# Feed-forward products as three products of rounded parts, with low parts from GpSimd and the modulation sums in blocks of their own

## The chip, the core and the metric

The kernel runs on one core of one Trainium2 chip. It is a hand-written program for the core's engines: TensorE (matmul and the load of its stationary operand), VectorE, ScalarE, GpSimd, and SyncE (SP), which issues the DMAs. Each engine runs its own instruction list in order, and semaphores order them against each other. The metric is the time of one execution on the device in microseconds. Before the change it is 2593.17 us (median of 3 runs, 2592.19 to 2593.20).

## What is computed

Two transformer blocks on 256 tokens of width 1024, in float32. The first has three kinds of self attention, a cross attention and a gated feed-forward layer. The second is a stack of two layers with a modulation of their inputs by a condition vector `c`, and a large expert layer after each mixer. Cut to what the change touches:

```python
# first block, at its end
h = _rmsnorm(x, norm_ffn[l])
gate, up = jnp.split(h @ w_gu[l], 2, axis=-1)      # 1024 -> 2 x 2816
x = x + (jax.nn.silu(gate) * up) @ w_down[l]       # 2816 -> 1024
...
# second block: six modulation vectors of 1024 for each of its two layers
mod = jax.nn.silu(c) @ ada_w[l] + ada_b[l]         # as the kernel computes it
```

The last line is written as the kernel before computes it: `ada_w` is 1024 x 6144 for each layer, the sums go to the tile `MOD`, 96 columns of 128 values.

## The kernel before

Activations lie with tokens on partitions in `X` (two blocks `b` of 128 tokens) and, turned by TensorE, with the width on partitions in `HT` (8 tiles `k` of 128, 256 tokens). Weights come in chunks of up to 4096 columns of 128 partitions (2 MB) in the order of the list `STREAM` (`_plan`, line 75). They go round a ring of three slots. `load` (line 1829) issues chunk i when chunk i-3 has been released by its last reader. SP issues all DMAs in the order of its list, so a load that waits holds back everything behind it.

`_plan` puts one chunk `("ada", l, j)` of the modulation weights behind each of 24 chunks from `("wo", 0)` on. VectorE takes such a chunk in `modulation()` (line 1289): four sums over 1024 products each (line 1300), then the bias. These calls stand at chosen places of VectorE's list: one ahead of self attention (1378), one ahead of the gains of `cross` and one behind them (1385, 1387), one behind cross attention (1390), one for each `gu` chunk (1401), six ahead of the adds of `down` (1404), and three in the even block (1685). `ada` chunks live in the same ring as the weights.

The feed-forward layer has 11 chunks `("gu", i)`, each with 256 columns of gate and 256 of up, and 6 chunks `("down", c)`, the last a half. For `gu`, `turned` (line 497) makes two tiles in PSUM per chunk, each of two halves over 8 tiles `k`: 32 products of 128x256. ScalarE puts silu of the gate tile into `silu_g`, VectorE multiplies it with the up tile into `act_t` (1397). For `down`, 88 products of 128x512 add up in four tiles of PSUM (line 649), and VectorE adds them to `X` (`add_to_x`, 1211).

The form with rounded parts is already there in two places: in the expert loop, and in the second layer's mixer for the chunks `("od", 1)` to `("od", 5)`. There a value w is split into high = round(w) and low = w - high, both written as `float32r`, and `in_parts` (line 466) makes three products, high*high, high*low, low*high. Of a weight chunk the high part is made by ScalarE (`high_part`, 898) into one of two buffers `w_high`, and the low part by VectorE (`low_part`, 1202) in place in the ring. `high_part` waits until the chunk two before it has been read. `split_ht` (1196) makes the parts of `HT` in two VectorE instructions.

GpSimd has one kind of work: one of every four columns of the one-hot matrices in the expert layers (line 1818).

## Time and profile before

| | us |
|---|---|
| median of 3 runs | 2593.17 |
| the profiled execution | 2588.24 |
| its span, first to last instruction | 2586.4 |

| engine | busy us | share of the span |
|---|---|---|
| TensorE, matmul | 2431.6 | 94% |
| TensorE, weight load | 2042.3 | 79% |
| VectorE | 1826.4 | 71% |
| ScalarE | 445.8 | 17% |
| GpSimd | 177.3 | 7% |

The mean granted clock of TensorE was 0.976 of full speed. The profile gives busy times of each engine, the chain of waits that ended last, groups of instructions by line, windows and timelines. A wait of one engine for another costs time only if it lies on that chain. An f32 product is recorded as two matmuls. A matmul's own duration is longer than its distance from the next, since they are pipelined; the distance is what a stream of them costs.

### The profile page before, as it was taken

To read this page: it belongs to the slowest core of one execution; us is meant where nothing else is said; L and a number is where in the kernel's file an instruction comes from. 1 tells how busy PE (TensorE), PEld (TensorE's weight loads), DVE (VectorE), ACT (ScalarE), POOL (GpSimd) and SP (SyncE) were. 2 spreads that over 40 slices of the span, in tenths; PEclk is the share of its full clock that TensorE was granted. 3 is DMA by queue.
4 is the path that set the end of the run, shared out by engine and by line. 5 is a ranking of instruction groups with operands and counts; after the bars stand their busy time and mean duration, and the time that the engine had idled before them with its cause. 6 is when DMAs were issued, how large, how long until landed. Compare 5 with 4: busy or idle time off the path is not lost.

```text
span 2586.4 us, 36542 instructions
## 1 busy us (share of the span) xinstructions
PE 2431.6 (94%) x13322; PEld 2042.3 (79%) x13322; DVE 1826.4 (71%) x3944; ACT 445.8 (17%) x921; POOL 177.3 (7%) x132
## 2 busy tenths in 40 slices
PE   8987999889999999999999988789999999999998
PEld 6655786355789789999999967478987999999997
DVE  2324334443979888888888865468998888888887
ACT  2322000011124310000000044311333000000001
POOL 0000000000048000000000000000850000000000
PEclk9988999999999999999999999899999999999999
DMA  5414678763231545555555553014125555555553
GB/s 213 160 43 153 251 279 308 304 233 111 88 109 42 177 165 184 189 187 186 186 187 187 186 200 124 33 66 155 66 73 178 190 184 189 184 189 186 187 184 133
DMA packets 87353, 429.93 MB, mean 166 GB/s; under 512 B 10080, under 2 KB 10720, under 8 KB 77152
## 3 DMA queue, kind: packets, MB, share of 16 engines
q1 hardware_dynamic: 87264, 428.75, 46.7%
q8 instruction: 55, 0.90, 0.1%
q14 instruction: 34, 0.28, 0.0%
HBM read 427.66 MB, written 1.05 MB: 166 GB/s over the span
## 4 chain that ended last, share of the span: by engine, by line
PE 81%; DVE 13%; DMA 3%; ACT 2%; issue 1%; DVEq 0%; ACTq 0%; PEldq 0%
PE ps L469 51%; PE ps L506 11%; PE ps L493 6%; DVE HN L1530 4%; PE ps L684 4%; DVE HN L1528 3%; PE ps L649 3%; DMA ring<-in_stream 2%; PE ps L536 1%; DVE ring L1300 1%; PE ps L554 1%; PE ps L518 1%; PE ps L671 1%; ACT arena L882 1%; ACT arena L912 1%
## 5 line engine op out<-in xcount | busy, mean ns | idle before, releaser
L469 PE MATMUL ps<-ring_rounded,HN_rounded 128*128 128x512 f32 x3072 | 742.1, 392 | 8.5 <-DVE ring_rounded L1548 5.1
L469 PEld LDWEIGHTS ps<-ring_rounded,HN_rounded 128*128 128x128 f32 x3072 | 560.8, 188 | 127.1 <-issue 15.6
L469 PE MATMUL ps<-ring_rounded 128*128 128x256 f32 x3264 | 619.4, 283 | 0.0
L1548 DVE TENSOR_TENSOR ring_rounded<-ring,ring_rounded 128x1024 fp32r<-128x1024 f32 x460 | 561.6, 1222 | 19.8 <-ACT ring_rounded L1040 12.7
L469 PEld LDWEIGHTS ps<-ring_rounded 128*128 128x128 f32 x3264 | 522.3, 191 | 7.9
L469 PE MATMUL ps<-HT_rounded,ring_rounded 128*128 128x256 f32 x1632 | 461.8, 283 | 0.0
L1544 DVE CAST ring_rounded<-ring 128x1024 fp32r<-128x1024 f32 x406 | 280.1, 690 | 162.4 <-DMA ring<-in_experts_u 160.9
L506 PE MATMUL ps<-HT,ring 128*128 128x256 f32 x1472 | 331.1, 386 | 12.2 <-DVE HT L1184 5.7
L506 PEld LDWEIGHTS ps<-HT,ring 128*128 128x128 f32 x1472 | 283.4, 194 | 55.3 <-issue 10.3
L469 PEld LDWEIGHTS ps<-HT_rounded,ring_rounded 128*128 128x128 f32 x1632 | 312.5, 191 | 7.9
L1818 POOL TENSOR_SCALAR HN<-iota,slots_t 128x128 f32<-128x128 f32 x128 | 177.1, 1387 | 1738.5 <-DVEq L1520 1703.1
L1050 ACT ACTIVATE HN<-ps 128x256 f32<-128x256 f32 x204 | 78.5, 385 | 1061.2 <-PE ps L469 1061.2
L684 PE MATMUL ps<-HT,ring 128*128 128x256 f32 x832 | 201.8, 380 | 3.7 <-DVE slots_t L1518 2.4
L1300 DVE CUSTOM_DVE_ANT_0 ring<-ring,arena 128x1024 f32<-128x1024 f32 x96 | 111.9, 1222 | 77.6 <-DMA ring<-in_stream 74.9
L684 PEld LDWEIGHTS ps<-HT,ring 128*128 128x128 f32 x832 | 148.0, 191 | 19.2 <-issue 2.8
L882 ACT ACTIVATE arena<-ps 128x512 f32<-128x512 f32 (+4 forms) x136 | 77.7, 581 | 479.7 <-PE ps L506 321.4
L493 PE MATMUL ps<-ring,HT 128*128 128x512 f32 (+3 forms) x384 | 151.9, 555 | 0.0
L710 PEld LDWEIGHTS ps<-HN 128*128 128x128 f32 x1024 | 129.2, 191 | 17.9 <-issue 7.4
L710 PE MATMUL ps<-HN 128*128 128x128 f32 x1024 | 138.6, 278 | 1.4 <-DVE arena L1540 1.3
L1637 DVE TENSOR_TENSOR HN<-HN,arena 128x256 f32<-128x256 f32 x204 | 129.8, 636 | 12.2 <-ACT HN L1050 11.4
L493 PEld LDWEIGHTS ps<-ring,HT 128*128 128x128 f32 x384 | 73.5, 193 | 74.2 <-issue 71.9
L1530 DVE TENSOR_SCALAR HN<-iota,slots_t 128x128 f32<-128x128 f32 x384 | 116.6, 372 | 0.0
(207 smaller groups left out, 1760.5 us busy)
## 6 DMA issues: line engine op xcount, KB each, us to landing
ring<-in_stream SPq DMA_DIRECT2D x69, 2048.0 KB, 8.4
ring<-in_experts_u SPq DMA_DIRECT2D x256, 512.0 KB, 4.4
ring<-in_experts_v SPq DMA_DIRECT2D x256, 512.0 KB, 3.6
ring<-in_stream SPq DMA_DIRECT2D x2, 1024.0 KB, 8.1
arena<-in_keys SPq DMA_DIRECT2D x2, 1024.0 KB, 14.0
ring<-in_stream SPq DMA_DIRECT2D x1, 1664.0 KB, 8.2
ring<-in_stream SPq DMA_DIRECT2D x1, 1040.0 KB, 19.5
X<-in_x SPq DMA_DIRECT2D x1, 1024.0 KB, 4.9
```

What stands on the lines that cost most here:

```text
L469: mm = pe.matmul(out_, p, q, start=(first and i == 0), stop=(last and i == 2))
L493: mm = pe.matmul(t[:, 0:n], src[:, k, b * P:(b + 1) * P], w[:, k, :], start=(k == 0), stop=(k == nk - 1))
L506: mm = pe.matmul(t[:, j * T:(j + 1) * T], w[:, k, i * 256 + j * P:i * 256 + (j + 1) * P], src[:, k, :], start=(k == 0), stop=(k == KT - 1))
L684: mm = pe.matmul(ps[:, 4 + n % 2, 0:T], pre_u[:, n % P_SLOTS, k * P:(k + 1) * P], HT[:, k, :], start=(k == 0), stop=(k == KT - 1))
L710: mm = pe.matmul(ps[:, 6 + u, t * P:(t + 1) * P], hot[:, u, 1, t, :], hot[:, u, 0, t, :], start=True, stop=True)
L882: ins = act.activation(dst, t if src is None else src(t), func)
L1300: step(dve.tensor_tensor_reduce(out=w[:, n], in0=w[:, n], in1=c_row, scale=1.0, scalar=0.0, op0=ALU.mult, op1=ALU.add, accum_out=MOD[:, at ...
L1530: ins = dve.tensor_scalar(hot[:, u, 1, t, :], iota, slots_t[:, 1, at_ + t:at_ + t + 1], slots_t[:, 2, at_ + t:at_ + t + 1], ALU.is_equal, ...
L1544: return dve.tensor_copy(dst, src)
L1548: return dve.tensor_tensor(dst, src, h.bitcast(F32), ALU.subtract)
L1637: dve.tensor_tensor(act_e[:, j % 2], act_e[:, j % 2], g, ALU.mult).then_inc(sem("split_steps"), 1)
L1818: pool.tensor_scalar(hot[:, g % 2, 1, GROUP - 1, :], iota, slots_t[:, 1, t:t + 1], slots_t[:, 2, t:t + 1], ALU.is_equal, ALU.mult).then_in ...
```

## The change

Both feed-forward matrices go over to three products of rounded parts (`turned_in_parts` for `gu`, `in_parts` inside the loop for `down`). Their 17 chunks join `IN_PARTS`: ScalarE makes their high parts, GpSimd their low parts in place in the ring. VectorE splits the activations: h by quarters (`split_ht`), and the gated activations of each chunk into `act_high` and `act_low` by a cast and a subtract behind the multiplication.

The modulation weights leave the stream and the ring. They come as 96 blocks of 1024 columns (512 KB) into three buffers of their own (seven from block 64 on), one sum a block. SP fetches them behind the chunks named in `BLOCKS_BEHIND`, each when the block before it in its buffer has been read. VectorE takes them at other places and in other numbers: none ahead of self attention, 6 behind the gains of `cross`, 5 behind cross attention, 3 for each `gu` chunk, 20 ahead of the adds of `down`, then 14, 4 and 14 in the even block. The silu of `c` moves on ScalarE behind the roots of `cross`.

```diff
-IN_PARTS = [("od", i) for i in range(1, 6)]
+IN_PARTS = [("gu", i) for i in range(FT // 2)] + [("down", i) for i in range(6)] + [("od", i) for i in range(1, 6)]
+ADA_BLOCKS = 96
+BLOCKS_BEHIND = {("wcq",): 3, ("gu", 0): 6, ("gu", 1): 5, ("ev", 0): 4, ("ev", 1): 3, ("pool",): 11, ("evs",): 7, ("evo", 1): 11}
+BLOCKS_BEHIND |= {name: 3 for name in [("gu", i) for i in range(3, 11)] + [("down", 0), ("down", 1)]}
+BLOCKS_BEHIND |= {("down", i): 4 for i in range(2, 6)}
+BLOCKS_A = 64
+BUFFER = [b % 3 if b < BLOCKS_A else (b - BLOCKS_A) % 7 for b in range(ADA_BLOCKS)]
...
+            def turned_in_parts(name, ht_ready=None):
+                w = parts(name)
+                for i in range(2):
+                    t = claim((name, i))
+                    for j in range(2):
+                        for k in range(KT):
+                            if ht_ready is not None and i == j == k % 2 == 0:
+                                pe.wait_ge(sem("ht_parts"), ht_ready + k // 2 + 1)
+                            c = slice(i * 256 + j * P, i * 256 + (j + 1) * P)
+                            mm = in_parts(t[:, j * T:(j + 1) * T], [p[:, k, c] for p in w], [h[:, k, :] for h in ht_parts], k == 0, k == KT - 1)
+                    released[name] = publish(mm, (name, i))
...
-            pe.wait_ge(sem("act_ready"), FT // 2)
...
+                pe.wait_ge(sem("act_ready"), (4 * c + nk) // 2)
...
+            act.wait_ge(sem("c_loaded"), 16)
+            act.activation(c_row, c_row, ACT.Silu).then_inc(sem("c_row"), 1)
+            high_part(("gu", 0))
             load_table(ACT.Exp)
...
+            high_part(("gu", 1))
             root("ffn", "wco")
             for i in range(FT // 2):
...
                 act.sem_inc(sem("silu"), 1)
+                high_part(IN_PARTS[i + 2])
+            for c in range(2, 6):
+                high_part(("down", c))
...
-                step(dve.tensor_copy(ht_parts[0], HT))
-                settle()
-                dve.tensor_tensor(ht_parts[1], HT, ht_parts[0].bitcast(F32), ALU.subtract).then_inc(sem("ht_parts"), 1)
+                quarter = [slice(2 * q, 2 * q + 2) for q in range(4)]
+                step(dve.tensor_copy(ht_parts[0][:, quarter[0]], HT[:, quarter[0]]))
+                for q in range(4):
+                    if q < 3:
+                        step(dve.tensor_copy(ht_parts[0][:, quarter[q + 1]], HT[:, quarter[q + 1]]))
+                        settle(1)
+                    else:
+                        settle()
+                    k = quarter[q]
+                    dve.tensor_tensor(ht_parts[1][:, k], HT[:, k], ht_parts[0][:, k].bitcast(F32), ALU.subtract).then_inc(sem("ht_parts"), 1)
...
+            def modulation(n):
+                for b in range(ada_done[0], ada_done[0] + n):
+                    dve.wait_ge(sem(f"ada_block{BUFFER[b]}_arrived"), 16 * (BUFFER[:b].count(BUFFER[b]) + 1))
+                    if b == 0:
+                        dve.wait_ge(sem("c_row"), 1)
+                    x = ada_block[BUFFER[b]]
+                    dve.tensor_tensor_reduce(out=x, in0=x, in1=c_row, scale=1.0, scalar=0.0, op0=ALU.mult, op1=ALU.add,
+                                             accum_out=MOD[:, b:b + 1]).then_inc(sem("ada_block_read"), 1)
+                ada_done[0] += n
...
-            modulation()
             attention(ATT["self"])
...
-            modulation()
             gain("cross", HT, col("norm_cross"))
-            modulation()
+            modulation(6)
             attention(ATT["cross"])
             dve.sem_inc(sem("cross_out"), 1)
-            modulation()
+            modulation(5)
...
+            split_ht()
             for i in range(FT // 2):
...
-                dve.sem_inc(sem("act_ready"), 1)
-                modulation()
+                pair = slice(2 * i, 2 * i + 2)
+                step(dve.tensor_copy(act_high[:, pair], act_f[:, i % 2]))
+                settle()
+                dve.tensor_tensor(act_low[:, pair], act_f[:, i % 2], act_high[:, pair].bitcast(F32), ALU.subtract).then_inc(sem("act_ready"), 1)
+                modulation(3)
             diagonal("end1", diag_f, col("final_norm"), factor=-0.5)
-            for c in range(6):
-                modulation()
+            for c in range(5):
+                modulation(4)
+            add_ada_bias(0)
...
         def _(pool):
+            for name in IN_PARTS[:split_no["od", 1]]:
+                pool.wait_ge(sem("weights_high"), split_no[name] + 1)
+                pool.tensor_tensor(weights_low(name), weights(name), weights_high(name).bitcast(F32), ALU.subtract).then_inc(sem("weights_low"), 1)
...
+            def fetch_block():
+                b = fetched[0]
+                if b == 0:
+                    sp.wait_ge(sem("stored"), STORED["cv"])
+                if BUFFER[b] in BUFFER[:b]:
+                    sp.wait_ge(sem("ada_block_read"), max(a for a in range(b) if BUFFER[a] == BUFFER[b]) + 1)
+                sp.dma_start(ada_block[BUFFER[b]], d["ada"][b]).then_inc(sem(f"ada_block{BUFFER[b]}_arrived"), 16)
+                fetched[0] += 1
...
                 load(i)
+                for _ in range(BLOCKS_BEHIND.get(name, 0)):
+                    fetch_block()
```

## Rows read from the trace of the kernel before

**Rows 1.** The page: busy times by engine; the chain that ended last, by engine.

```profile
PE 2431.6 (94%) x13322; PEld 2042.3 (79%) x13322; DVE 1826.4 (71%) x3944; ACT 445.8 (17%) x921; POOL 177.3 (7%) x132
...
PE 81%; DVE 13%; DMA 3%; ACT 2%; issue 1%; DVEq 0%; ACTq 0%; PEldq 0%
```

**Rows 2.** TensorE's timeline, feed-forward stage: start us, length us, instruction, [idle before].

```profile
269.23 28.48 PE L506 MATMUL ps<-HT,ring 128*128 128x256 f32 x128
...
370.61 27.89 PE L506 MATMUL ps<-HT,ring 128*128 128x256 f32 x128 [0.52 <-DMA ring<-in_stream]
...
428.20 69.02 PE L649 MATMUL ps<-ring,arena 128*128 128x512 f32 x160 [0.91 <-DVEq L1400]
...
498.84 7.03 PE L649 MATMUL ps<-ring,arena 128*128 128x512 f32 x16
```

**Rows 3.** The chain in order of time: start us, length us, engine and line.

```profile
203.76 1.14 DVE ring L1300
...
210.59 16.66 PE ps L506 x64
...
505.57 1.23 DVE ring L1300
...
511.06 0.69 DVE X L1218
```

**Rows 4.** TensorE's timeline where three products are made: expert loop, then odd block.

```profile
2401.11 0.28 PE L469 MATMUL ps<-ring_rounded 128*128 128x256 f32 x1
...
2403.98 2.91 PE L469 MATMUL ps<-ring_rounded,HN_rounded 128*128 128x512 f32 x12
...
1567.70 0.40 PE L469 MATMUL ps<-ring_rounded,parts 128*128 128x512 f32 x1
...
1568.40 0.40 PE L469 MATMUL ps<-ring_rounded,parts 128*128 128x512 f32 x1
```

**Rows 5.** Single lines, odd block: duration ns least/median/most, first and last start us.

```profile
L905 ACT ACTIVATE parts<-ring x5: 3613/3619/3622, 1515.7 to 1561.2; 128x4096 fp32r<-128x4096 f32 x5
...
L1205 DVE TENSOR_TENSOR ring_rounded<-ring,parts x5: 4416/4424/4425, 1522.3 to 1564.8; 128x4096 fp32r<-128x4096 f32 x5
...
L1198 DVE CAST parts<-HT x1: 1227/1227/1227, 1514.8 to 1514.8; 128x2048 fp32r<-128x2048 f32 x1
...
L469 PE MATMUL ps<-parts x160: 392/395/468, 1526.8 to 1582.6; 128*128 128x512 f32 x160
```

**Rows 6.** GpSimd and VectorE side by side: two single lines, then timelines.

```profile
L1818 POOL TENSOR_SCALAR HN<-iota,slots_t x128: 1322/1380/2473, 739.3 to 1914.7; 128x128 f32<-128x128 f32 x128
...
L1528 DVE TENSOR_TENSOR HN<-iota,slots_t x128: 673/684/694, 739.3 to 1914.8; 128x512 f32<-128x512 f32 x128
...
841.75 2.47 POOL L1818 TENSOR_SCALAR HN<-iota,slots_t 128x128 f32<-128x128 f32 x1 [0.42 <-PE ps L710]
...
841.66 1.21 DVE L1548 TENSOR_TENSOR ring_rounded<-ring,ring_rounded 128x1024 fp32r<-128x1024 f32 x1
842.79 0.68 DVE L1528 TENSOR_TENSOR HN<-iota,slots_t 128x512 f32<-128x512 f32 x1
...
1912.21 2.47 POOL L1818 TENSOR_SCALAR HN<-iota,slots_t 128x128 f32<-128x128 f32 x1 [0.42 <-PE ps L710]
```

**Rows 7.** A window (busy us by engine, clock, DMA share, GB/s); two timeline rows.

```profile
210.00:227.00 17.00, 16.41 (x64) 13.91 (x64) 5.88 (x11) 0.60 (x1) 0.00 (x0) 0.83 0.26 109
...
203.82 1.09 PE L518 MATMUL ps<-ident,HN 128*128 128x128 f32 x8 [3.54 <-DVE HN L1165]
...
269.24 0.69 DVE L1184 TENSOR_TENSOR HT<-ps,cols 128x512 f32<-128x512 f32 x1 [0.16 <-PE ps L518]
```

**Rows 8.** Two windows (last columns clock, DMA share, GB/s); DMA issues, 260 to 520.

```profile
370.61:398.50 27.89, 27.89 (x128) 24.24 (x128) 10.64 (x20) 1.19 (x2) 0.00 (x0) 1.00 0.82 301
...
560.00:575.00 15.00, 13.17 (x50) 8.29 (x49) 9.59 (x19) 2.69 (x5) 0.00 (x0) 1.00 0.92 359
...
ring<-in_stream SPq DMA_DIRECT2D x35, 2048.0 KB, 8.5
```

More of the change, by code:

```diff
@@ L75, in _plan @@
 def _plan():
-    ada = [("ada", l, j) for l in range(2) for j in range(12)]
-    order = [("win", i) for i in range(5)] + [("mla",), ("ck",), ("cv",)]
-    for name in [("wo", 0), ("wo", 1), ("wcq",), ("wco",)] + [("gu", i) for i in range(FT // 2)] + [("down", i) for i in range(6)]:
-        order += [name, ada.pop(0)]
-    for name in [("ev", 0), ("ev", 1), ("ev", 2)]:
-        order += [name, ada.pop(0)]
-    order += [("evs",), ("evo", 0), ("evo", 1)] + [("pq", 0, i) for i in range(4)]
+    order = [("win", i) for i in range(5)] + [("mla",), ("ck",), ("cv",), ("wo", 0), ("wo", 1), ("wcq",), ("wco",)]
+    order += [("gu", i) for i in range(FT // 2)] + [("down", i) for i in range(6)]
+    order += [("ev", 0), ("ev", 1), ("ev", 2), ("evs",), ("evo", 0), ("evo", 1)] + [("pq", 0, i) for i in range(4)]
     order += [("od", i) for i in range(6)] + [("odo", 0), ("odo", 1)] + [("pq", 1, i) for i in range(4)]
@@ L203, in program @@
         mem = r3(one.take(2 * D), NB)
-        c_row = mem[:, 1, :]
+        ada_at = parts_at + 3 * SLOT
+        ada_block = [arena[:, ada_at + i * D:ada_at + (i + 1) * D] for i in range(3)]
+        c_row = arena[:, ada_at + 3 * D:ada_at + 4 * D]
+        one.take(ada_at + 4 * D - one.at)
         cross_k = r3(one.take(4 * T), 4)
@@ L208, in program @@
         cross_o = r3(cqk.rearrange("p a b -> p (a b)"), NB)
-        ffn = Region(start_reuse)
-        act_t = r3(ffn.take(FT * T), FT)
+        ffn = Region()
+        ffn.take(2 * FT * T)
+        act_high, act_low = [r3(act_parts_r[:, i * FT * T:(i + 1) * FT * T], FT) for i in range(2)]
         silu_g = r3(ffn.take(2 * 512), 2)
         diag_f = ffn.take(D)
+        assert ffn.at <= parts_at
+        act_f = cross_k.rearrange("p (n a) t -> p n a t", n=2)
         two = Region()
@@ L224, in program @@
         bn = two.take(2 * 8)
-        two.at = parts_at + 3 * SLOT
         pool_mat = two.take(2 * 4 * T).rearrange("p (s g t) -> p s g t", s=2, g=4)
         tri_2 = two.take(P)
+        ada_block = list(ada_block) + [two.take(D) for _ in range(4)]
+        assert two.at <= parts_at
         three = Region()
@@ L648, in _ @@
                         for half in range(2):
[L649 to L650 removed]
+                            mm = in_parts(down[2 * b + half], [a[:, kt, b * P:(b + 1) * P] for a in (act_high, act_low)],
+                                          [p[:, k, half * 512:(half + 1) * 512] for p in w], kt == 0, kt == FT - 1)
                             if kt == FT - 1:
@@ L1683, in _ @@
             gain("mix_0", HT, g, mod(0, 0))
-            for i in range(3):
-                modulation()
+            modulation(14)
             diagonal("b_s", diag_2, col("b_s"), 4)
@@ L1916, in _ @@
                 if name == ("evs",):
+                    for _ in range(BLOCKS_BEHIND[("pool",)]):
+                        fetch_block()
                     load_keys(0)
```

59 lines of the change are left out of this document (22 added, 37 removed).

## The prediction

> **What bounds the kernel now.** I read the page's busy times and its chain first [rows 1]: TensorE is busy 94% of the span and carries 81% of the chain that ended last. So a saving has to come from TensorE's instructions or from a place where TensorE waits. The chain names both kinds in the stretch that the change touches, from the cross attention to the end of the first block. The timeline of TensorE gives the feed-forward stage [rows 2]: it starts at 269.23 us, its first part (`w_gu`) runs until the second (`w_down`) starts at 428.20, and that ends at 498.84 + 7.03 = 505.87. Start to end is 236.6 us: 159.0 for the 11 `gu` chunks, 77.7 for `down` with its `spread`. The idle times in brackets are short, and where they name the ring's transfer they are short, as 0.52 us at 370.61. The stage is bound by the products themselves.
>
> The chain in order of time [rows 3] shows two places where TensorE waits for VectorE's modulation sums (L1300). Before `wcq`, four sums from 203.76 on stand ahead of the gains, so that the products begin at 210.59. At the stage's end the last four sums start at 505.57, when the products are over, and the residual add (L1218) starts only at 511.06.
>
> **The products.** An f32 product is recorded as two matmuls. In steady running 128 records of 128x256 take 27.89 us [rows 2], 0.218 each, 0.436 for a product. There are 11 x 32 = 352 of them: 153.4 us. For `down`, 160 records of 128x512 take 69.02, 0.431 each, 0.863 for a product, 88 products, 75.9 us. The kernel already has the new form elsewhere. In the expert loop eight triples of 128x256 run from 2401.11 to 2403.98 [rows 4]: 2.87 / 24 = 0.120 each, 0.359 for a triple. In the odd block one triple of 128x512 follows the other after 0.70 us [rows 4]. So `gu` costs 352 x 0.359 = 126.4 us (11.5 a chunk) and `down` 88 x 0.70 = 61.6 (11.2 a chunk, 5.6 for the last); with the spread's 2.0, 190.0. TensorE alone would save 236.6 - 190.0 = 46.6 us. The f32 stretch ran at a granted clock of 1.00 [rows 8], so no slow clock flatters the ratio.
>
> **What feeds them.** Each chunk of 4096 columns now needs a rounded high part from ScalarE, 3.62 us [rows 5], and a low part. VectorE makes such a low part in 4.42 us [rows 5]; the change gives it to GpSimd. No row shows a subtract there: its only operation takes 1.38 us for 128 columns [rows 6]. The bounds are 4.4 us (VectorE's row) and 44 us (32 times the GpSimd row, if none of it were fixed cost). An operation so small is mostly fixed cost, so I stay near the lower row and take twice VectorE's, P = 8.85. The Trainium skill (GPSIMD Engine Reference, 3.1 Elementwise) has 4497 ns against VectorE's 2293 for a two-input f32 operation of 2048 columns, a ratio of 1.96, which by that page would be 8.7 us as an estimate; no row here shows it.
>
> There are two buffers for high parts. The high part of chunk i+2 can start only when TensorE has finished chunk i, and behind it comes the low part. So two chunks take at least 3.8 + P + 11.5 = 24.2 us with the semaphores (23.9 in `down`), 12.1 each: longer than TensorE's 11.5. Only if P is under about 7.7 does it hide.
>
> **Where GpSimd and VectorE meet.** The trace shows that they are not independent [rows 6]. The GpSimd operation has a median of 1.38 us and a longest of 2.47. The long one starts at 841.75 beside a VectorE subtract of 1024 columns with both inputs in SBUF (841.66 to 842.87), behind which another two-input operation follows at once, to 843.47. The second layer has such a stretched GpSimd operation at the same place of its program, from 1912.21. Beside the two-input operation of 512 columns alone, which goes with every one of the 128 (0.68 us each), the median isn't stretched. It looks as if GpSimd stood still until VectorE's run of two-input operations ended. What VectorE does when GpSimd came first no row shows: its cost is bounded by nothing and by a wait of P for each low part. The Trainium skill (SBUF — State Buffer, Who interferes with whom) says the pair of ports that both use is an exclusive lock for a whole instruction; the stretched row agrees, with 1.09 us over the median. By that rule the low part and VectorE's two-input work are done in turns.
>
> I take the turns as the likeliest. VectorE's share a `gu` chunk is a cast of 512 (about 0.4: a quarter of the 1.23 for 2048 is 0.31, and part of that is fixed [rows 5]), a subtract of 512 (0.68 [rows 6]) and three sums at a pitch of 1.15 [rows 3]: 4.7 us. With P that makes 13.6, and with handing over 13.7 us a chunk, more than 12.1. Counting from the stage's start, with the first two low parts ready: chunk 0 ends at 11.5, chunk 1 at 23.0; VectorE runs until 17.1, low part 2 until 26.0, chunk 2 until 37.5; eight more at 13.7 make 147.1. `down` starts at 149.3 and, with four sums and P for each chunk in turns (13.5 us), its five whole chunks end at 160.5, 175.3, 188.8, 202.3 and 215.8; the half one ends at 221.4 and the spread at 223.4. That saves 13.2 us instead of 46.6. If GpSimd waits for one VectorE instruction at most, the stage takes about 203, VectorE ends some 6 us behind, and it saves 27.
>
> **What lies around the stage.** Before `wcq` the sums now stand behind the gains. The gains need only the transposes, which end at 204.91 [rows 7], so TensorE starts one gain later, at about 205.9: 4.7 us. It ran `wcq` in 16.66 us where 64 records take 14.0 in steady running, at a granted clock of 0.83 behind its wait of 5.7 [rows 7]; the shorter wait should leave it like the start of the feed-forward stage, which lost 0.6. That gives 2.0 more, 6.7 together (bounds 4.7 to 7.3). At the end the adds no longer stand behind sums: 511.06 - 505.87 = 5.2 us, if the sums of blocks 60 to 63, whose transfers wait behind the chunk ('ev', 0), have arrived. That chunk is asked for 16.8 us ahead of the end, and 2 MB land in 8.5 [rows 8], so they should (bounds 0 and 5.2).
>
> New costs: the activations h are split in quarters ahead of `gu`. The last gain ends at 269.93 [rows 7], then come two casts and one subtract, so TensorE starts 2.5 us later, and for three quarters it waits 0.4 each, as a quarter takes VectorE 1.1 and TensorE 0.72; less the 0.6 that the start lost before, 3.0 us. The odd block uses the same quarters: 4 x 1.1 instead of 1.23 and about 2.3 (a little over half of the 4.42 for 4096 [rows 5]), 0.9 us, and there TensorE starts at 1526.8, the moment the first low part ends (1522.27 + 4.42) [rows 5]. It is paid in full.
>
> At nothing: the sums removed ahead of self attention lay beside the `cv` products, which ended later. The 32 blocks that move into the even block (14, 4, 14, at 1.15 us 16.1 at most) lie beside three `ev` chunks of 14 us each and two `evo` chunks; without that cover the last 14 would cost 16 us. SP's queue now holds each load behind block transfers, and those behind sums. The load of chunk i+4 waits for the sums of chunk i; they end about 7 us behind its products, and the load itself is due only after 11.5, so 4 us are left. ScalarE makes chunk 0's high part ahead of `cross_q`, hidden by 14 us of `wcq`; chunk 1's (3.6) is over before the first root of `ffn`. Five sums stand ahead of the `wco` adds; if low part 1 gets between them, the adds come 6 us late. I take 2 us (bounds 0 and 6).
>
> **The sum** for the turns: 13.2 + 6.7 + 5.2 - 3.0 - 0.9 - 2.0 = 19.2 us. With one instruction's wait it is 33. I take 21, close to the first, as GpSimd in the stretched row waited for two instructions. The profiled execution took 2588.24 us, which gives 2567. It lies 4.9 below the median of the runs (2593.17, from 2592.19 to 2593.2), so the median goes to 2572.
>
> **The rivals.** *No turns.* GpSimd and VectorE work side by side, as the median of the 128 GpSimd rows has it. Then two chunks take 24.2 us; the stage is 199, saves 37.5, and all together 45: 2548. For it speaks that the 128 two-input operations beside GpSimd stay within 0.67 and 0.69 us; against it the two stretched rows.
>
> *The low part is short* (under 7.7 us). TensorE is the bound, all 46.6 are kept, in all 54.6: 2539.
>
> *The transfers.* Before, the ring moved 301 GB/s [rows 8], 4.19 MB in 14 us. The `down` chunks with four blocks need the same bytes in 11.2. At 301 a `down` chunk takes 13.9 and a `gu` chunk (3.67 MB) 12.2: 211 us, 25 saved, 2560. Against it: 359 GB/s in another stretch [rows 8].
>
> *Slower: the low part is long.* The stage pays P in series in 14.5 low parts. The saving of 19.2 is gone at P = 8.85 + 19.2 / 14.5 = 10.2 us, and from there each microsecond costs 14.5: at P = 12 it is 2620. For it: GpSimd's row has a fixed cost of over 1 us. Against: 10.2 would be 2.3 times VectorE's time.
>
> That the three products are not cheaper can be left out: both sizes stand in rows.
>
> **How the numbers follow.** Turns 0.48 (2560 to 2590), no turns 0.22, short low part 0.08, transfers 0.07, long low part 0.15. The range leaves out the ends of the last and goes from 2537 to 2596; the likeliest case alone has 2560 to 2590. A measurement tells about 0.2% (5 us) from no change. All cases but the long low part are faster, save a tail of 0.08 of the turns with P near 10: faster 0.77, same 0.08, slower 0.15.
>
> **What would show it.** In the new trace: 24 matmuls of 128x256 in 2.87 us; GpSimd's subtract of 4096 near 8.9; `gu` chunks 13.7 us apart, with about 2 us in which TensorE waits for GpSimd; VectorE's casts and sums stretched to as much as 9 us, or idle, while GpSimd runs. Sums that keep 1.22 us beside GpSimd would refute the turns. Waits of `fetch_block` that hold a weight load would mean that the cover in SP's queue was misread.

## The result, and the profile after

| | before | after |
|---|---|---|
| time, median of 20 runs each, side by side | 2593.11 us (2588.93 to 2600.22) | 2587.09 us (2578.09 to 2590.17) |
| profiled execution | 2588.24 us | 2588.06 us |
| its span, granted clock | 2586.4 us, 0.976 | 2586.3 us, 0.967 |
| busy: TensorE, VectorE, GpSimd, ScalarE | 2431.6, 1826.4, 177.3, 445.8 us | 2406.8, 1980.7, 330.2, 506.1 us |

The ratio is 0.9974, with a 95% interval of 0.9966 to 0.9982. The change gains 6 us, where the prediction had 21. The profiled execution of before lay 4.9 us below the median that the prediction started from, and that of after lies 1.0 above its own. So their spans are equal to 0.1 us, and the 6 us can't be seen in them. What can be seen is where the steps went another way than forecast.

The page of after, first the busy times and the share of the chain by engine, as in [rows 1], then three groups of instructions (busy us, mean ns of one, idle before):

```profile
PE 2406.8 (93%) x13762; PEld 2065.3 (80%) x13762; DVE 1980.7 (77%) x3958; ACT 506.1 (20%) x938; POOL 330.2 (13%) x149
...
PE 74%; DVE 19%; DMA 2%; ACT 2%; issue 2%; DVEq 0%; ACTq 0%; PEldq 0%
...
L483 PE MATMUL ps<-parts 128*128 128x256 f32 (+1 forms) x864 | 186.3, 314 | 14.6 <-POOL ring_rounded L1853 12.1
...
L1853 POOL TENSOR_TENSOR ring_rounded<-ring,parts 128x4096 fp32r<-128x4096 f32 (+1 forms) x17 | 152.2, 8955 | 337.5 <-ACT parts L929 337.5
L1332 DVE CUSTOM_DVE_ANT_0 arena<-arena 128x1024 f32<-128x1024 f32 x96 | 173.4, 1845 | 28.2 <-DMA arena<-in_ada 26.8
```

VectorE's share of the chain rose from 13% to 19%, at TensorE's cost. GpSimd's low part takes 9.0 us, as assumed (8.85). But the same modulation sum, 1.22 us by itself, now has a mean of 1.85 over its 96 instances. VectorE's timeline after the first `gu` chunk shows why, with GpSimd's row beside it (start us, length us):

```profile
286.12 1.22 DVE L1332 CUSTOM_DVE_ANT_0 arena<-arena 128x1024 f32<-128x1024 f32 x1
287.26 10.03 DVE L1332 CUSTOM_DVE_ANT_0 arena<-arena 128x1024 f32<-128x1024 f32 x1
297.22 0.68 DVE L1431 TENSOR_TENSOR arena<-arena,ps 128x512 f32<-128x512 f32 x1
297.93 0.43 DVE L1434 CAST act_parts<-arena 128x512 fp32r<-128x512 f32 x1
298.39 9.47 DVE L1436 TENSOR_TENSOR act_parts<-arena,act_parts 128x512 fp32r<-128x512 f32 x1
...
286.88 9.32 POOL L1853 TENSOR_TENSOR ring_rounded<-ring,parts 128x4096 fp32r<-128x4096 f32 x1 [31.71 <-ACT parts L929]
298.31 9.01 POOL L1853 TENSOR_TENSOR ring_rounded<-ring,parts 128x4096 fp32r<-128x4096 f32 x1 [2.10 <-ACT parts L929]
...
422.73 8.94 POOL L1853 TENSOR_TENSOR ring_rounded<-ring,parts 128x4096 fp32r<-128x4096 f32 x1 [4.87 <-ACT parts L929]
436.08 9.96 POOL L1853 TENSOR_TENSOR ring_rounded<-ring,parts 128x4096 fp32r<-128x4096 f32 x1 [4.41 <-ACT parts L929]
460.66 8.85 POOL L1853 TENSOR_TENSOR ring_rounded<-ring,parts 128x4096 fp32r<-128x4096 f32 x1 [14.62 <-ACT parts L929]
```

The sum at 287.26 was next when GpSimd began at 286.88. It ends at 297.29, 1.1 us behind GpSimd (296.20), which is about its own length: it stood still until the low part was over. The subtract at 298.39 ends 0.54 us behind its low part. This is the direction of the exclusion that before had no row for: GpSimd first, VectorE waits. In the other direction GpSimd waits for little. Each low part starts 0.08 us behind its high part, and the longest (9.78, 9.96 and 10.04 us for about 9.0) waited inside for the one VectorE instruction that was running, 1.1 us at most.

In the `gu` phase the low parts start 13.7 us apart (eight steps from 313.28 to 422.73), and TensorE goes over to `down` at 418.57. That is 149.2 us after the stage's start at 269.39 (forecast 149.3). VectorE has no gap in these steps: from 283 to 434 us it waits for only one thing other than GpSimd, 0.5 us for a block. But what starts each low part is neither VectorE nor TensorE. ScalarE's high parts, a low part, and SyncE's queue:

```profile
349.44 3.62 ACT L929 ACTIVATE parts<-ring 128x4096 fp32r<-128x4096 f32 x1 [7.49 <-DMA ring<-in_stream]
363.43 3.64 ACT L929 ACTIVATE parts<-ring 128x4096 fp32r<-128x4096 f32 x1 [6.16 <-DMA ring<-in_stream]
...
353.14 9.02 POOL L1853 TENSOR_TENSOR ring_rounded<-ring,parts 128x4096 fp32r<-128x4096 f32 x1 [4.04 <-ACT parts L929]
...
350.82 2.62 SPq L1961 DMA_DIRECT2D arena<-in_ada  x3
353.48 0.43 SPq L1877 DMA_DIRECT2D ring<-in_stream  x1
```

The low part from 340.00 to 349.10 holds up VectorE's subtract, and with it the sums behind. The first sum then frees a block buffer, and the three fetches leave the queue from 350.82 on. The load behind them goes out at 353.48 and lands for the high part at 363.43, and the next low part but one starts at 367.14. This round is 27.1 us for two chunks. All eight high parts from 322.52 to 419.01 wait for their loads in this way.

In `down`, with four blocks to a chunk, the rhythm breaks: from 436.08 to 460.66 are 24.6 us. The rest of the profile says what happened. First TensorE's waits (timeline, in brackets), then ScalarE's high parts, then SyncE's queue:

```profile
446.09 0.50 PE L483 MATMUL ps<-parts,act_parts 128*128 128x512 f32 x1 [3.10 <-POOL ring_rounded L1853]
469.57 0.79 PE L483 MATMUL ps<-parts,act_parts 128*128 128x512 f32 x1 [12.22 <-POOL ring_rounded L1853]
...
432.37 3.63 ACT L929 ACTIVATE parts<-ring 128x4096 fp32r<-128x4096 f32 x1 [9.72 <-DMA ring<-in_stream]
456.97 3.62 ACT L929 ACTIVATE parts<-ring 128x4096 fp32r<-128x4096 f32 x1 [20.97 <-DMA ring<-in_stream]
...
433.86 13.63 SPq L1961 DMA_DIRECT2D arena<-in_ada  x4
447.53 0.43 SPq L1877 DMA_DIRECT2D ring<-in_stream  x1
448.31 11.46 SPq L1961 DMA_DIRECT2D arena<-in_ada  x4
459.82 0.43 SPq L1877 DMA_DIRECT2D ring<-in_stream  x1
```

TensorE waits for GpSimd (12.22 us), GpSimd for ScalarE (14.62), ScalarE for a weight load (20.97). That load left SyncE's queue only at 447.53. Four block fetches (L1961) stood ahead of it from 433.86 on, and a fetch waits until the sum three blocks back has freed its buffer. One of those sums was held up by the low part that started at 436.08:

```profile
437.47 9.66 DVE L1332 CUSTOM_DVE_ANT_0 arena<-arena 128x1024 f32<-128x1024 f32 x1 [0.21 <-DMA arena<-in_ada]
```

It ended at 447.13, the load went out at 447.53 and took until 456.97 to land. So a load waits for fetches, these for sums, these for a low part, and what waits for the load in the end is a later low part. The waits of SyncE, from 265 to 515 us (total, times, longest), put nearly all of it in one line, `gu` and `down` together:

```profile
SPq L1961 <- DVE MOD L1332: 199.2, 51, 10.9
```

TensorE's granted clock falls with its waits. Over the `gu` phase (269.4 to 420 us) it is 0.93, where before and experiment a have 1.00. Behind the wait of 12.22 us (0.76 from 469.5 to 481.7 us) it is at the lower of its two levels (1.2 GHz) at first: triples of 128x512 start 1.28 us apart (470.16, 471.44, 472.72, 474.00) until 475.28, and 0.69 apart from 475.99 on. By these pitches, as an estimate, this makes the products 2.6 us longer.

The end, again on VectorE's timeline; the adds (L1254) answer to 511.06 in [rows 3]:

```profile
494.72 1.23 DVE L1332 CUSTOM_DVE_ANT_0 arena<-arena 128x1024 f32<-128x1024 f32 x1 [1.17 <-DMA arena<-in_ada]
502.35 1.23 DVE L1332 CUSTOM_DVE_ANT_0 arena<-arena 128x1024 f32<-128x1024 f32 x1 [6.39 <-DMA arena<-in_ada]
507.07 1.23 DVE L1332 CUSTOM_DVE_ANT_0 arena<-arena 128x1024 f32<-128x1024 f32 x1 [1.06 <-DMA arena<-in_ada]
508.35 2.69 DVE L1254 TENSOR_TENSOR X<-X,ps 128x512 f32<-128x512 f32 x4
```

The last product ends at 501.36 + 0.40 = 501.8, and the adds wait for the last sums until 508.35. From there on both kernels need nearly the same: 2586.4 - 511.1 = 2075.3 us before, 2586.3 - 508.4 = 2077.9 after. In the profiled executions below this stretch takes 2073.5 to 2079.6 us, so the start of the adds is a good gauge for each experiment, to within these 6 us of the whole time.

### The profile page after: what moved, and what is told of

Same layout as the page of the kernel before. It is cut to its first block, busy times and chain, and to the rows that moved or that the text cites. A ratio compares the mean times of both kernels' runs of the same rounds, so it can differ in the third digit from the quotient of the medians.

```text
span 2586.3 us, 37527 instructions
## 1 busy us (share of the span) xinstructions
PE 2406.8 (93%) x13762; PEld 2065.3 (80%) x13762; DVE 1980.7 (77%) x3958; ACT 506.1 (20%) x938; POOL 330.2 (13%) x149
## 4 chain that ended last, share of the span: by engine, by line
PE 74%; DVE 19%; DMA 2%; ACT 2%; issue 2%; DVEq 0%; ACTq 0%; PEldq 0%
PE ps L483 52%; PE ps L533 7%; PE ps L520 6%; DVE arena L1332 4%; DVE HN L1567 4%; PE ps L708 4%; DVE HN L1565 3%; DMA arena<-in_ada 2%; DVE act_parts L1434 2%; DVE act_parts L1436 1%; PE ps L563 1%; PE ps L581 1%; PE ps L545 1%; PE ps L695 1%; ACT arena L936 1%
## 5 line engine op out<-in xcount | busy, mean ns | idle before, releaser
L1585 DVE TENSOR_TENSOR ring_rounded<-ring,ring_rounded 128x1024 fp32r<-128x1024 f32 x460 | 562.0, 1222 | 19.2 <-ACT ring_rounded L1069 12.2
L708 PE MATMUL ps<-HT,ring 128*128 128x256 f32 x832 | 201.8, 380 | 3.7 <-DVE slots_t L1555 2.4
L483 PE MATMUL ps<-parts 128*128 128x256 f32 (+1 forms) x864 | 186.3, 314 | 14.6 <-POOL ring_rounded L1853 12.1
L1853 POOL TENSOR_TENSOR ring_rounded<-ring,parts 128x4096 fp32r<-128x4096 f32 (+1 forms) x17 | 152.2, 8955 | 337.5 <-ACT parts L929 337.5
L1332 DVE CUSTOM_DVE_ANT_0 arena<-arena 128x1024 f32<-128x1024 f32 x96 | 173.4, 1845 | 28.2 <-DMA arena<-in_ada 26.8
L533 PE MATMUL ps<-HT,ring 128*128 128x256 f32 x768 | 179.0, 394 | 3.3 <-ACT HT L897 2.5
L533 PEld LDWEIGHTS ps<-HT,ring 128*128 128x128 f32 x768 | 151.2, 199 | 26.6 <-issue 4.9
L483 PEld LDWEIGHTS ps<-parts 128*128 128x128 f32 x864 | 146.0, 199 | 24.1 <-POOL ring_rounded L1853 13.6
L708 PEld LDWEIGHTS ps<-HT,ring 128*128 128x128 f32 x832 | 148.0, 191 | 19.2 <-issue 2.8
## 6 DMA issues: line engine op xcount, KB each, us to landing
arena<-in_keys SPq DMA_DIRECT2D x2, 1024.0 KB, 13.5
```

What stands on the lines that cost most here:

```text
L483: mm = pe.matmul(out_, p, q, start=(first and i == 0), stop=(last and i == 2))
L533: mm = pe.matmul(t[:, j * T:(j + 1) * T], w[:, k, i * 256 + j * P:i * 256 + (j + 1) * P], src[:, k, :], start=(k == 0), stop=(k == KT - 1))
L708: mm = pe.matmul(ps[:, 4 + n % 2, 0:T], pre_u[:, n % P_SLOTS, k * P:(k + 1) * P], HT[:, k, :], start=(k == 0), stop=(k == KT - 1))
L1332: dve.tensor_tensor_reduce(out=x, in0=x, in1=c_row, scale=1.0, scalar=0.0, op0=ALU.mult, op1=ALU.add, accum_out=MOD[:, b:b + 1]).then_inc( ...
L1585: return dve.tensor_tensor(dst, src, h.bitcast(F32), ALU.subtract)
L1853: pool.tensor_tensor(weights_low(name), weights(name), weights_high(name).bitcast(F32), ALU.subtract).then_inc(sem("weights_low"), 1)
```

## The experiments

Theory: the exclusion between GpSimd's low parts and VectorE's work on SBUF is behind the 13.7 us of a `gu` chunk; in `down` and at its end, the order in SyncE's queue and the three block buffers add waits that the prediction had at nothing. Rivals: GpSimd's 9.0 us behind load and high part are too long by themselves; transfers bound the stage; VectorE would be the bound in any case. All ratios are against the kernel before, run on the same chip.

### e: without the blocks 11 to 63

```
-BLOCKS_BEHIND |= {name: 3 for name in [("gu", i) for i in range(3, 11)] + [("down", 0), ("down", 1)]}
-BLOCKS_BEHIND |= {("down", i): 4 for i in range(2, 6)}
...
-                modulation(3)
...
-            for c in range(5):
-                modulation(4)
```

> The changed kernel without the modulation blocks 11 to 63 and their sums (the modulation is partly zero): of VectorE's work in the feed-forward stage the product, the cast and the subtraction of each chunk (about 1.8 us) remain beside GpSimd's low parts. Theory (the sums and their fetches make up the difference, the exclusion hits only what VectorE runs): a gate-and-up chunk takes 11.5 to 12.5 us instead of 13.8, the stage from its start to the additions about 200 us instead of 239, about 2550. Rival (GpSimd's 9.0 us behind a high part of 3.5 us and a load of 10 us bound a chunk by themselves): chunks stay at 13 us or more, about 2570.

2550.28 us, ratio 0.9839 (0.9823 to 0.9854). GpSimd's low parts, of which three stand here, and one of ScalarE's high parts:

```profile
323.11 9.03 POOL L1851 TENSOR_TENSOR ring_rounded<-ring,parts 128x4096 fp32r<-128x4096 f32 x1 [2.45 <-ACT parts L929]
336.22 9.00 POOL L1851 TENSOR_TENSOR ring_rounded<-ring,parts 128x4096 fp32r<-128x4096 f32 x1 [4.08 <-ACT parts L929]
347.70 9.02 POOL L1851 TENSOR_TENSOR ring_rounded<-ring,parts 128x4096 fp32r<-128x4096 f32 x1 [2.49 <-ACT parts L929]
...
344.00 3.62 ACT L929 ACTIVATE parts<-ring 128x4096 fp32r<-128x4096 f32 x1 [5.11 <-PE ps L483]
```

Two chunks take 24.6 us (323.11 to 347.70), 12.3 each. The prediction had 24.2 for the path over two high-part buffers. And that path it is: no high part of `gu` waits for a load here, each waits for TensorE. GpSimd alone costs 0.8 us a chunk over TensorE's 11.5; the sums, and the fetches and loads that wait for them, are the other 1.4. The rival falls.

### b: sums with one input

```
-                    dve.tensor_tensor_reduce(out=x, in0=x, in1=c_row, scale=1.0, scalar=0.0, op0=ALU.mult, op1=ALU.add,
-                                             accum_out=MOD[:, b:b + 1]).then_inc(sem("ada_block_read"), 1)
+                    dve.tensor_reduce(MOD[:, b:b + 1], x, AX, ALU.add).then_inc(sem("ada_block_read"), 1)
```

> The sums of the modulation blocks read one input instead of two (the multiplication by c is left out, so the modulation is not the reference's); everything else is as in the changed kernel, the low parts on GpSimd too. The operation is about as long by itself (1.2 us). Theory (two-input operations of VectorE wait for GpSimd's): the sums keep their 1.2 us beside a low part instead of a mean of 1.85, blocks come free earlier, the loads behind them go out earlier, and the down phase loses most of its waits; about 2560 to 2570. Rival (VectorE waits for GpSimd in any operation, or SyncE's queue is late for another reason): within 3 us of 2587.

2545.62 us, ratio 0.9828 (0.9813 to 0.9843), more than expected. Every block is still fetched and every sum still has its 1.2 us. VectorE's groups from 265 to 515 us, the sum and the cast in b, then both in after:

```profile
L1332 DVE TENSOR_REDUCE MOD<-arena 128x1 f32<-128x1024 f32 x71 | 83.6, 1215 | 29.5 <-DMA arena<-in_ada 28.8 <-DVE HT L1216 0.2
...
L1433 DVE CAST act_parts<-arena 128x512 fp32r<-128x512 f32 x11 | 6.6, 598 | 0.4
```

```profile
L1332 DVE CUSTOM_DVE_ANT_0 arena<-arena 128x1024 f32<-128x1024 f32 x53 | 107.7, 2072 | 19.4 <-DMA arena<-in_ada 19.4
L1434 DVE CAST act_parts<-arena 128x512 fp32r<-128x512 f32 x11 | 47.8, 4341 | 0.4
L1436 DVE TENSOR_TENSOR act_parts<-arena,act_parts 128x512 fp32r<-128x512 f32 x11 | 42.4, 3852 | 0.4
L1431 DVE TENSOR_TENSOR arena<-arena,ps 128x512 f32<-128x512 f32 x11 | 7.5, 681 | 11.5 <-PE ps L483 11.5
```

With one input a sum keeps its 1.22 us beside a low part. A `gu` chunk takes 12.3 us, as in e, and its high parts wait for TensorE again. So neither the number of sums nor the transfers made the 13.7 us, but what kind of operation a sum is. Sums that are not held up also free their buffers in time. Through which of the two the 13.7 come, VectorE's lost time itself or the late loads, e and b can't part, as both take the two away together. In after, three kinds wait: two inputs in SBUF (sum, subtract) and the cast from SBUF to SBUF, which has only one (4.34 us on average for 0.43). The product, with one of its inputs in PSUM, does not: in b one runs at 296.31 for 0.69 us, inside the low part from 288.58 to 297.55. The Trainium skill (SBUF — State Buffer, Who interferes with whom) has an exclusive lock on a pair of ports, held for a whole instruction, which a VectorE operation takes if it has two SBUF inputs or runs in a two-port mode. The trace agrees, with the 10.03 us of the sum at 287.26 and the 1.22 of b's; that the cast is in such a mode fits its 4.34, and no run here tells more of it.

### c: without the blocks of the down phase

```
-BLOCKS_BEHIND |= {("down", i): 4 for i in range(2, 6)}
...
-            for c in range(5):
-                modulation(4)
```

> The twenty modulation blocks 44 to 63 and their sums are left out (the modulation of layer 2 is partly zero), so that in the down phase SyncE's queue carries the weight loads alone. Theory (the down phase is long since its weight loads are held behind block fetches, which wait for sums, which wait for GpSimd): the chunks of the down phase follow at 11.5 to 12.5 us, the phase takes 66 to 75 us instead of 90, and the additions follow the last product at once; 16 to 24 us less, 2563 to 2571. Rival (only GpSimd's low parts and the exclusion set the pace of the phase, not the queue): 5 us less at most.

2565.36 us, ratio 0.9910 (0.9895 to 0.9925). The `gu` phase is nearly as in after (148.3 us, with its first `down` product at 418.2). SyncE's queue then holds loads alone:

```profile
422.33 58.56 SPq L1877 DMA_DIRECT2D ring<-in_stream  x6
```

The low parts of `down` start 11.0 to 13.5 us apart, the adds at 485.79 instead of 508.35: 22.6 us. That takes queue and sums away together. The next one leaves both in place, and h, on top of a, takes the queue alone.

### d: four block buffers

```
-BUFFER = [b % 3 if b < BLOCKS_A else (b - BLOCKS_A) % 7 for b in range(ADA_BLOCKS)]
+BUFFER = [b % 3 if b < BLOCKS_C else (0, 1, 2, 7)[(b - BLOCKS_C + 2) % 4] if b < BLOCKS_A else (b - BLOCKS_A) % 7 for b in range(ADA_BLOCKS)]
...
+        ada_block = list(ada_block) + [two.take(D) for _ in range(4)] + [cross_v.rearrange("p b n -> p (b n)")]
```

> From block 11 on the modulation blocks go round four buffers instead of three (the fourth is a tile that the stage does not use); nothing else is changed. A fetch then waits for the sum four blocks back. Theory (the queue behind the block fetches is what the down phase waits for): each group of four fetches waits for at most three sums of its own step less, the phase loses 5 to 10 us, about 2579. Rival (the pace is set by low parts and transfers): within 2 us of 2587.

2576.18 us, ratio 0.9950 (0.9936 to 0.9964). The adds start at 497.17, 11.2 us earlier, with GpSimd's work as in after. The same exclusion, one buffer more, and half of c's gain: the shallow buffers are a cost of their own. Of the 11.2 us, 2.3 come ahead of `down`, whose first product is at 416.27 instead of 418.57.

### a: low parts by VectorE

```
+                modulation(1)
+                low_part(IN_PARTS[i + 2])
+                modulation(2)
...
             for c in range(5):
+                if c < 4:
+                    low_part(("down", c + 2))
                 modulation(4)
...
-            for name in IN_PARTS[:split_no["od", 1]]:
-                pool.wait_ge(sem("weights_high"), split_no[name] + 1)
-                pool.tensor_tensor(weights_low(name), weights(name), weights_high(name).bitcast(F32), ALU.subtract).then_inc(sem("weights_low"), 1)
```

> VectorE makes the low parts in place of GpSimd: one more VectorE operation of 4096 columns (4.42 us by the rows of before) in each step of the feed-forward stage, and GpSimd is idle there. Theory (an operation with two inputs on either of VectorE and GpSimd holds up the other, and the stretched sums in turn hold up the block fetches and the weight loads behind them in SyncE's queue): VectorE has 9.7 us of work for each step of the gate-and-up phase against 11.5 us of TensorE, nothing is stretched, so the step falls from 13.8 us to 11.5 to 12.3, the down phase from 90 us to 66 to 75, and the kernel takes about 2547. Rival (the loads alone bound the stage, whatever the engines do): steps stay at 13.8 us and the time at about 2585. Rival (VectorE becomes the bound, since it has the most to do): about 2575.

2556.72 us, ratio 0.9876 (0.9861 to 0.9891), so more work on the busier engine gains 25 us against the changed kernel by the ratios, 30 by the medians. VectorE's low parts in `gu` and `down`:

```profile
339.94 4.43 DVE L1241 TENSOR_TENSOR ring_rounded<-ring,parts 128x4096 fp32r<-128x4096 f32 x1 [0.64 <-ACT parts L929]
351.36 4.43 DVE L1241 TENSOR_TENSOR ring_rounded<-ring,parts 128x4096 fp32r<-128x4096 f32 x1 [0.63 <-ACT parts L929]
362.80 4.43 DVE L1241 TENSOR_TENSOR ring_rounded<-ring,parts 128x4096 fp32r<-128x4096 f32 x1 [0.64 <-ACT parts L929]
...
427.30 4.43 DVE L1241 TENSOR_TENSOR ring_rounded<-ring,parts 128x4096 fp32r<-128x4096 f32 x1 [8.69 <-ACT parts L929]
445.00 4.43 DVE L1241 TENSOR_TENSOR ring_rounded<-ring,parts 128x4096 fp32r<-128x4096 f32 x1 [7.29 <-ACT parts L929]
```

A `gu` chunk takes 11.4 us, TensorE's own time, and TensorE is busy for the whole of 270 to 420 us. VectorE as the bound in any case is refuted with it. In `down` the queue's waits stay, with no GpSimd in the game: 8.7 and 7.3 us. The phase with its last sums takes 85.9 us (393.2 to 479.13) instead of the 66 to 75 expected, which is the 10 us by which 2547 was missed.

### h: a queue of its own for the blocks

```
+            for b in range(ADA_BLOCKS):
+                if b == BLOCKS_A:
+                    pool.wait_ge(sem("x_ready"), X_READY["end1"])
+                issue_block(pool, b)
```

This stands on top of a; `fetch_block` on SyncE's side is empty.

> Low parts by VectorE (as in a_low_on_vector), three block buffers, but all modulation blocks are fetched by GpSimd's queue, which has nothing else to do there; SyncE's queue holds weight loads alone. Theory (order in SyncE's queue is what holds the loads in the down phase): chunks of the down phase follow at 11.5 to 12.5 us, the additions start at 461 to 466 instead of 479.1, about 2541. Rival (transfers in flight or VectorE's work bound the phase, whatever the queue): within 3 us of a_low_on_vector's 2557. Rival (fetches issued by GpSimd cost VectorE or the transfers something): slower than a_low_on_vector.

2554.04 us, ratio 0.9842 (0.9826 to 0.9858): by its ratio 9 us below a, by the medians 3, and not the 16 that the theory had. The loads are in time now, and the last product ends at 459.2. But the adds start at 472.81:

```profile
461.69 1.23 DVE L1332 CUSTOM_DVE_ANT_0 arena<-arena 128x1024 f32<-128x1024 f32 x1 [5.88 <-DMA arena<-in_ada]
...
467.18 1.22 DVE L1332 CUSTOM_DVE_ANT_0 arena<-arena 128x1024 f32<-128x1024 f32 x1 [3.02 <-DMA arena<-in_ada]
470.30 1.23 DVE L1332 CUSTOM_DVE_ANT_0 arena<-arena 128x1024 f32<-128x1024 f32 x1 [1.89 <-DMA arena<-in_ada]
471.53 1.22 DVE L1332 CUSTOM_DVE_ANT_0 arena<-arena 128x1024 f32<-128x1024 f32 x1
```

The sums had fallen behind, since with three buffers a block needs sum, issue and landing (6.6 us at the median beside the loads, 6.2 in a) in a ring. The order in the queue was only a part of the step; the depth of the block buffers is another. The theory as expected for h was too narrow.

### f and f2: a with four buffers

f is a and d together. f2 also puts one of the four sums of a `down` chunk ahead of the low part:

```
-                modulation(4)
+                modulation(1)
+                if c < 4:
+                    low_part(("down", c + 2))
+                modulation(3)
```

> Low parts by VectorE (as in a_low_on_vector) and four block buffers (as in d_four_buffers) together. a_low_on_vector left VectorE waiting 8.7, 7.3 and 3.2 us in the down phase for high parts whose loads stood behind block fetches. Theory (the queue holds the loads, and two causes add up): most of these 19 us go, the additions after the down phase start at 466 to 470 instead of 479.1, about 2545. Rival (the down phase of a_low_on_vector is bound by VectorE's own work of 4.4 us and four sums per chunk, or by TensorE at a lower clock): at most 3 us below a_low_on_vector's 2557.

> As f_vector_four, but in the down phase one sum stands ahead of each low part and three behind it, instead of four behind it, as in the gate-and-up phase of a_low_on_vector, which ran without a wait. Theory (sums queued behind a low part that itself waits for a held-back load close a ring of waits: load, high part, low part, sum, fetch, load): 0 to 6 us below f_vector_four. Rival (with four buffers the ring is open already): the same as f_vector_four within 2 us.

f: 2537.81 us, ratio 0.9771 (0.9754 to 0.9789), the adds at 459.66. f2: 2538.86, ratio 0.9780 (0.9762 to 0.9798), the adds at 457.23. f gained more over a than expected (27 us by the ratios, 19 by the medians, for 12); the order in f2 made no difference that these runs tell. In neither does the trace list a wait of TensorE between the split of h and the last product.

### g: no low part beside the sums ahead of the adds of `wco`

```
                 pool.wait_ge(sem("weights_high"), split_no[name] + 1)
+                if name == ("gu", 1):
+                    pool.wait_ge(sem("ht_parts"), 4)
```

> The changed kernel with one wait more: GpSimd makes the low part of the second gate-and-up chunk only after the rounded parts of h are made, instead of beside the five sums ahead of the additions of the cross attention's output. Theory (that low part stretches a sum from 1.2 to 8.4 us and puts the additions and with them the start of the feed-forward stage off): the first addition comes at about 250 instead of 256.2, the stage starts 4 to 6 us earlier, and the kernel takes 2581 to 2583. Rival (the stage start is bound by TensorE's product of the cross attention's output, which ends at the same time anyway): within 1.5 us of 2587.

2581.82 us, ratio 0.9951 (0.9936 to 0.9966), against 0.9974 of the changed kernel. The pair below is the last sum ahead of the adds and the first add, in after and then in g:

```profile
247.71 8.54 DVE L1332 CUSTOM_DVE_ANT_0 arena<-arena 128x1024 f32<-128x1024 f32 x1 [1.27 <-DMA arena<-in_ada]
256.19 1.27 DVE L1254 TENSOR_TENSOR X<-X,ps 128x512 f32<-128x512 f32 x2
```

```profile
247.56 1.22 DVE L1332 CUSTOM_DVE_ANT_0 arena<-arena 128x1024 f32<-128x1024 f32 x1 [0.95 <-DMA arena<-in_ada]
...
248.71 0.68 DVE L1254 TENSOR_TENSOR X<-X,ps 128x512 f32<-128x512 f32 x1
```

The split of h starts at 263.59 instead of 267.88. This one low part cost 4.3 us of stage start. The adds of `down` come 9.6 us earlier (498.77), more than that; what the shifted start changes on the way was not taken apart.

### k: the last four sums behind the adds

```
-            for c in range(5):
+            for c in range(4):
                 modulation(4)
...
-            modulation(14)
+            modulation(18)
```

> The changed kernel with the last four of the down phase's sums moved behind the additions, into the row of sums of the next layer's start (14 become 18). In the changed kernel the last product ends at 501.8 and the additions wait for those sums until 508.35. Theory (the blocks of the last four sums stand in SyncE's queue behind a weight load and arrive last, so the additions wait for them and not for TensorE): the additions start at 499 to 501, and 5 to 8 us are gained, 2579 to 2582. Rival (the next layer's start is bound by VectorE, so that the four sums cost there what they save here): within 2 us of 2587.

2578.41 us, ratio 0.9945 (0.9926 to 0.9963). The adds start at 499.55, ahead of the last product, 8.8 us earlier than in after; the even block hides the four sums.

### l and m: all of it, with either engine

l is f2 with k's edit. m is the changed kernel with d's, g's and k's, the low parts on GpSimd.

> f2_vector_four_order with the last four sums behind the additions as well. There the last product ends at 456.9 and the additions start at 457.2, so the sums can cost only the 3 us by which the first addition could go ahead of the last product. Theory: the additions start at 453 to 455, 2 to 4 us below f_vector_four and f2_vector_four_order, about 2535. Rival (VectorE bounds the next layer's start): 0 to 4 us above them.

> The changed kernel, low parts by GpSimd, with d_four_buffers, g_low1_later and k_last_sums_later together: the same three side costs mended as in l_vector_four_later (four buffers, no low part beside the sums ahead of the additions, last four sums behind the additions), so that only the engine of the low parts differs between the two. By spans one at a time they gave 13.2, 9.4 and 10.5 us against the changed kernel's 2586.3, but the first and the third both mend the end of the down phase. Theory (the exclusion between GpSimd's low parts and VectorE's sums remains, 13.5 us for each gate-and-up chunk against 11.4): 2562 to 2568, some 30 us above l_vector_four_later. Rival (the exclusion costs only what it sets off in SyncE's queue, which is mended here): below 2550.

l: 2534.32 us, ratio 0.9776 (0.9763 to 0.9789). m: 2562.49, ratio 0.9880 (0.9864 to 0.9897). The adds of l start at 453.86, when TensorE has just finished its first outputs, those of m at 485.55. In m a `gu` chunk still takes 13.3 us (eight steps of the low parts from 310.54 to 416.58), and its casts have a mean of 7.14 us:

```profile
L1435 DVE CAST act_parts<-arena 128x512 fp32r<-128x512 f32 x11 | 78.5, 7137 | 0.4
```

So GpSimd's help costs 28 us against doing the low parts on VectorE, with the same three mends in both. Not all side costs are mended in m, though: eight of its high parts from 319.34 to 412.87 still wait for loads that stood behind fetches, as in after. GpSimd's low parts with the fetches in a queue of their own were not run, so how much of a `gu` chunk's 13.3 us would stay without the late loads is open. l beats both kernels: 2.2% below the kernel before, 2% below the changed one by the ratio of the two ratios. It is no faster than f by its ratio.

## Why the prediction missed

The direction was right and the size was not: 21 us forecast, 6 measured, and 2572 for 2587. Step by step, by the profiled executions:

- **The products.** Right. TensorE makes a `gu` chunk in 11.4 us where nothing holds it up (a), for 11.5, and all of `down` in 62.4 (l), for 63.6.
- **The low part.** P = 8.85 was right: 8.85 to 9.0 us undisturbed, 4.58 for 2048 columns. The rivals of a short and of a long low part fall with it.
- **Turns in the `gu` phase.** Right in size, 149.2 us to `down` for 149.3, and in one half of the mechanism: a low part shuts VectorE's two-input work out for its whole length, as b shows, and VectorE's 4.7 us of work and 9.0 us of standing still fill its step. The other half is wrong. The prediction let GpSimd wait for VectorE's whole run, "as GpSimd in the stretched row waited for two instructions". By [rows 6] it waited for one: 842.87 - 841.75 = 1.1 us, and it was 1.09 over the median; two would have been 1.7. In the new trace it waits 1.1 us at most. For that case the prediction had a stage of about 203 us and a saving of 33 in all, not 19. That the step came out at 13.7 all the same goes with the late loads (SyncE's queue, below), so the agreement to 0.1 us is in part luck.
- **The stage's start.** Mis-sized. `wcq` ends at 205.42 + 15.74 = 221.2 instead of 210.59 + 16.66 = 227.3: 6.1 us, for 6.7. But "if low part 1 gets between them, the adds come 6 us late. I take 2 us" was too low: g shows 4.3. The stage starts at 269.39 (before: 269.23) where the terms, with 2.5 for the split, gave 267.0. The quarters start as forecast, with 2.4 us of TensorE's wait at the split.
- **SyncE's queue.** This is the step that failed: "the load itself is due only after 11.5, so 4 us are left". The cover is gone in `gu` already, where the high parts wait for loads from 322.52 on. What they cost there is open; the step is no longer than the 13.7 us of the sum. In `down` there are four blocks to a chunk; their sums stand behind a low part, and each fetch waits for a sum. The products end 232.4 us after the stage's start, not 223.4: 9.0 us, of which 0.5 are the quarters' waits that the prediction had counted elsewhere, and about 2.6 TensorE's lower clock behind its longest wait. c and d show queue and buffers as the cause with the low parts on GpSimd: the products of `down` take 83.2 us in after (418.6 to 501.8), 75.6 in d, 69.6 in c (418.2 to 487.8). With the low parts on VectorE they take 77.3 in a and 64.6 in h (394.6 to 459.2). The text named the waits of `fetch_block` as what would show it, and their row is the clearest of the new trace.
- **The end of `down`.** "so they should (bounds 0 and 5.2)": 5.2 us were taken as gained, and none were. The last sums arrive late, and the adds start 6.6 us behind the last product (before: 5.2), outside both bounds. k gets them back, and 2 more.
- **Behind the stage.** The odd block was to cost 0.9. From the adds to the end the loss is 2077.9 - 2075.3 = 2.6 us. The rest, 1.7, is smaller than the 6 us by which this stretch differs among the profiled executions.

The sum for the turns was 19.2 us. Less 2.4, 8.5 (the 9.0 without the 0.5), 6.6 and 1.7 it is 0.0, and the profiled executions differ by 0.2. The other 6 us of the measured gain are in the spread of the profiled runs about their medians. The rival of the transfers would have set a floor of its own; l refutes it, whose `down` phase moves 343 GB/s (402 to 457 us) while TensorE waits for nothing.

## What to carry to other kernels

Before work goes to an idle engine, ask which instructions of the busy one it shuts out, and for how long at a time: a 9 us operation on GpSimd cost more than the 4.4 us that it took off VectorE. Where one queue carries both weight loads and small fetches that wait for buffers, every wait of a fetch is a wait of the load behind it. Walk such a ring (load, operand, sum, buffer, fetch, load) once for each ratio of fetches to loads, and count with the stretched duration of its longest member. A term that leaves "4 us" of cover under an assumed order deserves both its bounds in the sum, as the unknown prices have. And where a step comes out at the forecast size, look at what each engine waited for in it before calling its mechanism right.

## What was not expected of the hardware

A cast of 512 columns from SBUF to SBUF, with one input, waits for GpSimd's low part just as a two-input operation does: in after its mean is 4.34 us for 0.43, in m 7.14. The prediction had casts in its list of what a low part would stretch, but nothing in its rows said so of an operation with one input. A one-input reduction of 1024 columns does not wait (1.22 us, b), nor does a product with an input in PSUM (0.69 us, b). Which of the casts and subtracts meets the lock depends on whose turn falls when. In after the two share it (4.34 and 3.85 us), in m nearly all of it falls on the cast (7.14 and 1.50).
